# The first transfers and the first split of a two-layer transformer kernel in another order

### What is the reference?

```python
def rms_norm(x, g):
    y = x * lax.rsqrt(jnp.mean(x * x, axis=-1, keepdims=True) + RMS_EPS)
    return y * g

def reference(x, g_mix, w_in, ..., g_final):
    for l in range(DEPTH):                      # 2
        h = rms_norm(x, g_mix[l])
        x = x + hybrid_mixer(h, w_in[l], ..., w_out[l])   # h @ w_in[l] first: 1024 x 2816
        h = rms_norm(x, g_ffn[l])
        if l % 2 == 0:
            x = x + swiglu(h, dense_w_gate[0], dense_w_up[0], dense_w_down[0])
        else:
            x = x + moe_swiglu(h, router_w[0], moe_w_gate[0], moe_w_up[0], moe_w_down[0])
    return rms_norm(x, g_final)
```

### What does the change do?

The two halves of x are the first transfers that SyncE issues, followed by the first two w_in blocks; the norm weights and the identity are issued by ScalarE, in this order. VectorE multiplies x with the norm weights before it splits w_in block 0, and makes that split after three of its four `lo_part`. ScalarE copies three `hi_part` before it splits block 0, and the fourth after.

```diff
--- before.py
+++ after.py
@@ -248,13 +248,10 @@
                 for i in range(4):
                     column_load(U_OUT[l] + i, w_out[l], KD, i * 256, 256)
 
-            sp.dma_start(cst[:, 0:C_IOTA], consts[:, 0:C_IOTA]).then_inc(e_in, 16)
-            w_in_loads(0, 0, 1)
-            gain_load(g_mix[0], 0)
             for half in range(2):
                 cols = slice(half * D // 2, (half + 1) * D // 2)
                 sp.dma_start(xs[:, :, cols], x_t[:, :, cols]).then_inc(x_in[half], 16)
-            w_in_loads(0, 1, 2)
+            w_in_loads(0, 0, 2)
             sp.dma_start(cst[:, C_IOTA:C_ALL], consts[:, C_IOTA:C_ALL]).then_inc(cst_in, 16)
             w_in_loads(0, 2, 3)
             mixer_sgu(0)
@@ -450,10 +447,13 @@
                             nc.scalar.activation(acts[half][:, t, g * HC:(g + 1) * HC], ps[:, t, 0:HC], ACT.Silu,
                                                  scale=small[:, 6 + t:7 + t]).then_inc(d_silu, 1)
 
+            act.dma_start(gain[:], g_mix[0].partition_broadcast(P)).then_inc(gain_in, 16)
+            act.dma_start(cst[:, 0:C_IOTA], consts[:, 0:C_IOTA]).then_inc(e_in, 16)
             root_table()
+            for b in range(3):
+                hi_part(0, b)
             split_w(0, KD * 256)
-            for b in range(4):
-                hi_part(0, b)
+            hi_part(0, 3)
             split_w(1, KD * 256)
             squares(0, 0, slice(0, 3 * D // 4))
             squares(0, 1, slice(3 * D // 4, D))
@@ -603,6 +603,8 @@
                 if tq is not None:
                     for b in range(4):
                         lo_part(tq, b)
+                        if q == 0 and b == 2:
+                            split(0, width=KD * 256)
                 if q == 0:
                     split(1, width=KD * 256)
                 dve.wait_ge(ss_ready, 4 * q + 4)
@@ -749,7 +751,6 @@
                             gained(2, ymix, g)
 
             nc.vector.memset(small[:, 30:31], 1.0).then_inc(warm, 1)
-            split(0, width=KD * 256)
             for b in range(4):
                 gained(0, ymix, b)
             norm(0, 0)
```

### What did one profiled run look like?

How to read it: one execution, slowest core, us unless ns; L and a number is a source line. 1 busy time by engine, 2 the same in 40 slices (tenths; PEclk the granted TensorE clock), 3 DMA queues, 4 the chain that set the end, 5 groups by cost and what they waited for, 6 DMA issues and landing times.

```text
span 1274.8 us, 19171 instructions
## 1 busy us (share of the span) xinstructions
PE 1247.1 (98%) x8001; PEld 1191.4 (93%) x8001; DVE 920.7 (72%) x614; ACT 793.0 (62%) x650; POOL 0.2 (0%) x4
## 2 busy tenths in 40 slices
PE   8999999999999999999999999999999999999995
PEld 7999999999999999899999989989989989989994
DVE  5556545445465578888878878879878888887885
ACT  5574444334565467777677767767767767766773
POOL 0000000000000000000000000000000000000000
PEclk9999999999998999999999999999999999999998
DMA  9644565553443659989999999999999999999991
GB/s 313 196 145 153 194 207 172 185 191 120 155 160 113 227 178 365 355 307 368 349 323 338 361 329 332 362 339 328 354 352 314 366 344 319 363 340 314 362 361 51
DMA packets 141649, 350.62 MB, mean 275 GB/s; under 512 B 6304, under 2 KB 66080, under 8 KB 133408
## 3 DMA queue, kind: packets, MB, share of 16 engines
q1 hardware_dynamic: 141600, 349.92, 77.4%
HBM read 348.85 MB, written 1.05 MB: 274 GB/s over the span
## 4 chain that ended last, share of the span: by engine, by line
PE 94%; DVE 2%; ACT 1%; SPq 1%; DMA 1%; issue 1%; DVEq 0%; ACTq 0%
PE ps L925 91%; PE ps L1248 2%; DMA raw<-in_w_in_dram 1%; PE ps L1012 1%; DVE wlo L577 0%; PE ps L1164 0%; ACT whi L324 0%; SPq L241 0%; PE ps L1041 0%; SPq L258 0%; ACT yb L351 0%; ACT pT L406 0%; PE ps L1073 0%; ACT z L387 0%; DVE xs L826 0%
## 5 line engine op out<-in xcount | busy, mean ns | idle before, releaser
L577 DVE TENSOR_TENSOR wlo<-raw,whi 128x2816 fp32r<-128x2816 f32 (+1 forms) x246 | 734.6, 2986 | 292.8 <-ACT whi L331 149.5
L324 ACT ACTIVATE whi<-raw 128x2816 fp32r<-128x2816 f32 x195 | 497.9, 2553 | 247.5 <-PE ps L925 247.5
L925 PE MATMUL ps<-whi,hThi 128*128 128x352 f32 (+1 forms) x1760 | 472.4, 316 | 1.1 <-ACT hThi L483 0.7
L925 PE MATMUL ps<-whi,hTlo 128*128 128x352 f32 (+1 forms) x1760 | 467.2, 313 | 0.0
L925 PE MATMUL ps<-wlo,hThi 128*128 128x352 f32 (+1 forms) x1760 | 466.6, 313 | 0.0
L925 PEld LDWEIGHTS ps<-whi,hThi 128*128 128x128 f32 x1760 | 318.9, 190 | 4.0 <-issue 1.7
L925 PEld LDWEIGHTS ps<-wlo,hThi 128*128 128x128 f32 x1760 | 319.9, 190 | 0.1
L925 PEld LDWEIGHTS ps<-whi,hTlo 128*128 128x128 f32 x1760 | 319.6, 190 | 0.0
L331 ACT ACTIVATE whi<-raw 128x2048 fp32r<-128x2048 f32 (+1 forms) x51 | 111.2, 2181 | 147.7 <-PE ps L925 140.6
L925 PE MATMUL ps<-whi,aThi 128*128 128x512 f32 (+1 forms) x560 | 171.1, 352 | 1.5 <-DVE aTlo L728 1.5
L925 PE MATMUL ps<-whi,aTlo 128*128 128x512 f32 (+1 forms) x560 | 168.4, 347 | 0.0
(11 more groups left out here) (143 smaller groups left out, 542.0 us busy)
## 6 DMA issues: line engine op xcount, KB each, us to landing
raw<-in_moe_w_gate_dram SPq DMA_DIRECT2D x64, 1408.0 KB, 8.2
raw<-in_moe_w_up_dram SPq DMA_DIRECT2D x64, 1408.0 KB, 8.3
raw<-in_moe_w_down_dram SPq DMA_DIRECT2D x64, 1408.0 KB, 8.1
raw<-in_w_in_dram SPq DMA_DIRECT2D x22, 1024.0 KB, 5.5
raw<-in_dense_w_gate_dram SPq DMA_DIRECT2D x8, 1408.0 KB, 6.0
raw<-in_dense_w_up_dram SPq DMA_DIRECT2D x8, 1408.0 KB, 6.0
raw<-in_dense_w_down_dram SPq DMA_DIRECT2D x8, 1408.0 KB, 6.3
raw<-in_w_out_dram SPq DMA_DIRECT2D x8, 1024.0 KB, 5.3
```

The source lines that it names most:

```text
L324: nc.scalar.activation(whi[:, s, first_part:], slot[:, first_part:], ACT.Copy).then_inc(hi_ready, 1)
L577: nc.vector.tensor_tensor(wlo[:, s, start:width], slot[:, start:width], whi[:, s, start:width].bitcast(f32), ALU.subtract).then_inc(lo_rea ...
L925: return nc.tensor.matmul(out_ap, lhsT, rhs, start=start, stop=stop)
```

### What were the times without the change?

| what | value |
|---|---|
| time, median of 3 runs | 1271.07 us (1270.93, 1271.07, 1278.26) |
| span of the profiled execution | 1274.8 us |
| TensorE (PE) busy | 1247.1 us, 98% |
| VectorE (DVE) busy | 920.7 us, 72% |
| ScalarE (ACT) busy | 793.0 us, 62% |
| mean granted TensorE clock | 0.991 |
| moved by DMA | 350.62 MB, mean 275 GB/s |

### Did it help?

About level: a run takes 0.5% more time than it did.

| | before | changed |
|---|---|---|
| median of 9 runs each | 1272.31 us (1270.87 to 1278.26) | 1279.32 us (1278.06 to 1280.56) |
| ratio, 95% interval | | 1.005 [1.0037, 1.0063] |
| span of the profiled execution | 1274.8 us | 1277.3 us |
| first w_in product begins | 14.20 us | 21.47 us |

A forecast was written before the change was run, and what follows sets the result against it. TensorE was taken as the bound (busy 801 of 810 us in the expert stage), so a later first product moves the end about equally. Weighing 5.1 us against 2 to 3 us added 4.5 us: 1275.6 us, range 1272.3 to 1278.5.

The forecast's parts named there:

- That the change would lose, inside one per cent: Whole kernel: 4.5 us added, 1275.6 us; chances 0.96 within 1%, 0.03 slower and 0.01 faster by over 1%.
- The path: Ahead of the first w_in product: warm-up ends near 12.6 us, three copies about 15.0, ScalarE's split 16.9, VectorE's 19.3.
- The landing of the identity: Kernel start: behind the norm weights on its queue, the identity lands at about 6 us, not 3.0, estimated from 353 GB/s.
- the forecast sum of 5.1 us: Kernel start, identity landing at about 6 us: the chain through VectorE's split ends at 19.3 us, 5.1 us later.
- The discount: Kernel start: identity landing at 3 to 4 us gives 2 to 3 us later; weighing both landings, 4.5 us added.
- The clock: TensorE around its first product: 0.50 of full clock for 2.1 us before; a longer idle gap may add 0.5 to 1 us.
- That x in front frees the path: Before the transposes: the gained x goes earlier and its 2.5 us leave the path, but the split takes its place.
- the first four transfers: Kernel start: identity, norm weights, x and first w_in block, 2.75 MB, in by about 10.8 us, need as long in another order.

### Why was the prediction right in its chain and wrong in its size, by the identity's landing?

What was measured, in one table (us; the lag is that of the first `qkT` copy, which before began at 35.6 us):

| kernel | identity lands | first w_in product | lag | time over its own before |
|---|---|---|---|---|
| before | 3.0 | 14.2 | 0 | 0 |
| before, norm weights and identity on ScalarE's queue | 8.1 | 17.2 | 1.7 | 1.2 |
| changed, w_in split ahead of the copies | 8.1 | 18.0 | 2.5 | 1.2 |
| changed, identity ahead of the norm weights | 4.1 | 16.8 | 2.8 | 2.4 |
| changed, 2 warm-up products | 8.4 | 17.9 | 4.8 | 4.7 |
| changed, identity first on SyncE | 5.4 | 19.2 | 5.9 | 3.9 |
| changed, 10 products in the gap | 8.0 | 21.6 | 6.2 | 6.2 |
| changed | 8.2 | 21.5 | 8.0 | 7.0 |

**The main cause.** The changed kernel is 7.0 us slower (1279.32 against 1272.31 us) because its first w_in product begins 7.3 us later, at 21.47 us instead of 14.20, and TensorE is the bound from there on. Two things make it up, and together they cost more than each alone. The identity, behind 0.52 MB of norm weights in ScalarE's queue, lands at 8.2 instead of 3.0 us; warm-up and transposes hang on it, so that the transposes begin 3.5 us later (15.09 against 11.57; 2.0 us of the 5.1 went into the wait for the gained x that was there before). And the split of w_in, 1.92 us on ScalarE and 2.29 on VectorE, which before was over ahead of the transposes, now stands behind three copies, so that from the first transpose to the first product it is 6.4 us instead of 2.6, another 3.75 us. With the split put ahead again, the lag was 2.5 us instead of 8.0, and the time 1273.74 us; with the two lines of ScalarE's queue exchanged and the split left behind, 2.8 us and 1275.02 us. Put on the kernel before, the late identity alone gave a lag of 1.7 us. A third, smaller part is TensorE's clock, which was at half speed for longer behind the longer gap.

**That the change would lose, inside one per cent.** Right: the forecast was slower by 4.5 us, within 1%, and it is 7.0 us, ratio 1.005. The path was forecast as it came: identity, warm-up, transposes, three copies, ScalarE's split, VectorE's split.

**The landing of the identity, the step that failed.** The prediction worked it out as about 6 us from the rate of 353 GB/s. That holds if the transfers run at this rate from about 2 us on and the two queues get equal bytes: twice 0.65 MB at 353 GB/s takes 3.7 us. It was 8.17 us. The norm weights were not held up by sharing: they took most of the bytes at first (by 4.1 us 0.36 MB against 0.12 MB in the other queue) and were in at 6.0 us. But by 6.0 us the two queues together had moved 1.07 MB and not 1.3, and 0.08 MB of the identity was still to come. With equal bytes and the full rate this rest would have taken 0.45 us, by estimate; it took 2.2, because the identity got 0.05 MB of 0.32 MB between 6 and 7 us and 0.02 of 0.46 MB after that, its packets being smaller and fewer than the other queue's. So some 0.5 us of the error is the slow start and some 1.7 us the identity's small share. With 8.2 instead of 6.0 the forecast sum of 5.1 us becomes 7.3, and 7.27 was measured. That it fits so closely is partly luck: the warm-up took 7.08 us and not 6.57, and the three copies ended 2.05 us after it (17.30 - 15.25), not 2.4. The Trainium skill (DMA: Bandwidth & Descriptors, Queues, rings and completion order) says that each DMA engine takes turns between the queues packet by packet. One stretch agrees, counted in the profile's packets: with the identity first on SyncE's queue, that queue moved 76 packets and ScalarE's 75 from 3 to 4 us, which were 0.07 MB and 0.31 MB of norm weights, so that equal turns gave the larger packets four times the bytes. With the change the counts from 6 to 7 us were not equal, 63 of the identity to 139. Why it got fewer turns there stays open.

**The discount that made it worse.** The sum was then averaged with a landing at 3 to 4 us, to 4.5 us in all with the clock included. No run with the identity behind the norm weights came near that: 8.0 to 8.4 us in five of them. With the identity ahead of them it landed at 4.1 us, and at the head of SyncE's queue at 5.4. The order of the two lines in the diff decided it, and the discount had no row behind it. The range ended at 1278.5 us, 0.8 us under the time.

**The clock.** Said to be 0.5 to 1 us more than before. The w_in products ran at 0.50 (1.2 GHz) for 4.5 us instead of 2.1; at half clock the 2.4 us more of it are worth 1.2 us, a little over the forecast. The whole of the half clock was worth about 1.8 us: with 10 products that nobody needs in the gap of 4.46 us, the products of w_in ran at 1.00, the first `qkT` copy came 1.8 us earlier, and the time was 1277.42 us. The start and the clock together are 8.5 us (7.3 + 1.2), of which 8.0 are seen at the first `qkT` copy; the rest is not resolved. Ahead of the fall TensorE had been idle each time: with the change between the transposes and the first product, in the kernel before for 2.0 us between warm-up and transposes. The length of the gap does not fix the price: behind gaps of 4.4 to 4.5 us the w_in products ran at 0.50 for 4.5 us with the change, for 3.4 us with the identity ahead of the norm weights and for 5.3 us with two warm-up products. The Trainium skill (TensorE: Matmul & The Clock Gate, What's actually happening) has a gate ahead of the array which passes half of the pulses or all, by how busy the array has been. The two levels, and the idle time ahead of each fall, agree with that.

**That x in front frees the path.** The product of x with the norm weights was over at 10.6 us, 2.7 us earlier than before (10.83 + 2.49 = 13.3), and that bought nothing: the transposes waited for the identity and its warm-up until 15.09. By estimate it would not have with an early identity either. Behind x, w_in was in at 12.2 us (with the split put ahead, ScalarE waited for it until 12.23) or, with the identity ahead of the norm weights, at 11.7. With 1.9 and 2.3 us of splitting this gives 15.9 to 16.4 us at the earliest, still later than the 14.20 of before. No run had an early identity and the split ahead with x in front. The prediction took it that the first four transfers need as long in any order and were in by about 10.8 us before. The traces give 11.5 us for the last of them before (the second half of x, 2.8 + 8.7) and 12.3 us with the change (w_in, 1.8 + 10.5), so 0.8 us more. And what comes last matters: w_in needs 4.2 us of splitting after it lands, while from the first product of x with the norm weights to the first w_in product it was 3.4 us before (10.83 to 14.20).

**What the end kept.** Of the 8.0 us at the first `qkT` copy 7.0 were left at the last mixer copy and in the medians. The first add to x after the mixer still lags by 8.0 us (118.7 against 110.7), so the difference of 1.1 us arose in the dense stage behind it, where TensorE's idle time is the same in both (from 60 to 300 us it is busy 235.37 us in either). The five test runs on the changed kernel lose 1.0 to 1.1 us between the first `qkT` copy and the last mixer copy as well (5.9 to 4.8 us with the identity first on SyncE's queue), and the kernel before with the two transfers on ScalarE's queue loses none (1.7 at both). So it comes with the changed order, but what makes the dense stage a little quicker stays open. The spans of the two profiled executions differ by 2.5 us only, since the one of before ran at half clock from about 405.5 to 415.8 us.

### What carries over to other kernels?

At the start of this kernel the transfers nearly fill the DMA engines, so their order mostly chooses what lands last (the first four were in by 11.5 us in one order and 12.3 in the other): put first the small ones that many instructions hang on (here 0.13 MB of identity ahead of 0.52 MB of norm weights: 1275.02 us instead of 1279.32 by two exchanged lines), then what needs the longest treatment after landing; this second part goes by the estimate above and not by a run. Work that is moved back is paid for where the engine's program order puts it: look for what ran in idle time before (a split while x was still loading) and stands in series after. When a sum rests on one landing time, take it from the bytes ahead of it in its own queue and from how small its packets are, and do not average it with a case that the order of issue excludes.

### What did the runs show of the hardware that was not expected?

- First in its own queue is not first in time. The identity, first on SyncE's queue, landed 2.2 us after issue when nothing else was issued elsewhere, and 4.7 us after issue when ScalarE issued norm weights in packets of 4 KB at the same moment; 0.4 us of that was a pause in which neither queue moved a packet. Behind those weights it took 6.8 to 7.2 us.
- The same 11 warm-up products took 6.47 to 7.96 us in the seven profiled executions that had them; sums of a few us at the start of a kernel have that much play.
- The granted clock reads 1.00 from the first product on, but the products came more slowly at first: in the kernel before, 5 records of warm-up products fell between 3 and 5 us and 11 between 7 and 9, both at 1.00. In the opening microseconds the spacing of the products tells the pace, the granted clock does not. The two windows of the kernel before:

```profile
3.00:5.00 2.00, 1.98 (x5) 1.00 1.01 335
...
7.00:9.00 2.00, 2.00 (x11) 1.00 0.97 347
```

- A gap of 2.0 us between warm-up and transposes was followed by a stretch at 0.50 in the kernel before; in the two runs where transposes and w_in products followed the warm-up with no gap over 0.2 us (w_in split first, identity late) there was none.
